# New order of early weight loads, row chunks and last pieces, and the gates' bank finished first

**Profiler page.** One profiled execution on the slowest core, in us unless ns is written; L12 is line 12 of the kernel. 1 busy time (PEld: TensorE's weight loads), 2 busy tenths in 40 slices (PEclk: granted clock), 3 DMA queues, 4 the chain that ended last, 5 costly groups with the idle time before them and its releaser, 6 DMA issues.

```text
span 1122.9 us, 12964 instructions
## 1 busy us (share of the span) xinstructions
PE 1058.7 (94%) x5146; PEld 448.4 (40%) x5146; DVE 279.2 (25%) x640; ACT 172.7 (15%) x285; POOL 8.5 (1%) x29
## 2 busy tenths in 40 slices
PE   9999999999999999999999888888999999998987
PEld 7866676544434343453333222222333333332322
DVE  3643455333222222331211111111111111111111
ACT  3532344300000000000100000000000000000001
POOL 1000000000000000000000000000000000000000
PEclk9999999999999999999999999998999999999999
DMA  9594227799999999999999999999999999999996
GB/s 336 97 348 179 75 104 297 292 407 387 423 430 429 428 426 429 429 431 431 431 432 428 430 431 430 432 432 430 432 430 431 419 431 430 432 431 425 428 428 255
DMA packets 37785, 427.45 MB, mean 381 GB/s; under 512 B 6227, under 2 KB 8372, under 8 KB 17908
## 3 DMA queue, kind: packets, MB, share of 16 engines
q1 hardware_dynamic: 35444, 426.34, 91.3%
q10 hardware_dynamic: 2304, 0.59, 0.2%
HBM read 424.29 MB, written 2.62 MB: 380 GB/s over the span
## 4 chain that ended last, share of the span: by engine, by line
PE 63%; DMA 31%; DVE 3%; issue 1%; SPq 0%; DVEq 0%; POOL 0%; POOLq 0%
PE bank L1876 22%; DMA store<-in_w_down_dram 16%; DMA store<-in_w_gate_up_dram 15%; PE bank L1923 15%; PE bank L1458 5%; PE bank L1467 4%; PE bank L1657 4%; PE bank L1797 3%; PE bank L1531 2%; PE bank L1859 2%; PE bank L1806 2%; PE bank L1892 1%; DVE flow L1318 1%; DVE flow L1321 1%; DVE flow L1308 1%
## 5 line engine op out<-in xcount | busy, mean ns | idle before, releaser
L1876 PE MATMUL bank<-store,flow 128*64 128x512 f32 x2048 | 449.4, 595 | 2.6 <-DMA store<-in_w_gate_up_dram 2.6
L1923 PE MATMUL bank<-store,flow 128*64 128x512 f32 x1008 | 237.1, 623 | 29.5 <-DMA store<-in_w_down_dram 15.7
L1876 PEld LDWEIGHTS bank<-store,flow 128*64 128x64 f32 x2048 | 143.8, 137 | 303.0 <-issue 292.6
L1307 DVE TENSOR_SCALAR flow<-bank 128x512 f32<-128x512 f32 x32 | 22.1, 692 | 643.0 <-PE bank L1876 643.0
L1923 PEld LDWEIGHTS bank<-store,flow 128*64 128x64 f32 x1008 | 73.9, 143 | 171.7 <-issue 146.8
L822 ACT ACTIVATE flow<-flow 128x512 f32<-128x512 f32 x32 | 20.1, 630 | 493.0 <-DVE flow L1307 493.0
L1806 PE MATMUL bank<-qkT 64*128 64x512 f32 x248 | 61.8, 615 | 0.0
L838 ACT COPY qkT<-bank 128x512 f32<-128x512 f32 x31 | 18.2, 586 | 267.0 <-PE bank L1923 267.0
L1458 PE MATMUL bank<-store 128*128 128x512 f32 x128 | 57.2, 595 | 0.0
L1467 PE MATMUL bank<-store 128*128 128x256 f32 x192 | 42.7, 380 | 0.8 <-issue 0.8
L1892 PE MATMUL bank<-ident,flow 128*128 128x128 f32 x128 | 20.5, 283 | 22.7 <-DVE flow L1318 22.7
(11 more groups left out here) (322 smaller groups left out, 614.7 us busy)
## 6 DMA issues: line engine op xcount, KB each, us to landing
store<-in_w_gate_up_dram SPq DMA_DIRECT2D x38, 4096.0 KB, 26.3
store<-in_w_down_dram SPq DMA_DIRECT2D x62, 2048.0 KB, 18.6
store<-in_w_gate_up_dram SPq DMA_DIRECT2D x51, 2048.0 KB, 15.4
store<-in_w_in_dram SPq DMA_DIRECT2D x6, 2048.0 KB, 21.8
store<-in_w_out_dram SPq DMA_DIRECT2D x1, 4096.0 KB, 19.1
store<-in_w_in_dram SPq DMA_DIRECT2D x2, 1024.0 KB, 9.0
store<-in_w_gate_up_dram SPq DMA_DIRECT2D x2, 1024.0 KB, 6.8
bias_by_distance<-flow SPq DMA_DIRECT2D x1, 1536.0 KB
```

What stands on the lines that cost most here:

```text
L1876: ins = mm(dst[SLOTS * hf:SLOTS * (hf + 1), :], rows[:, c:c + SLOTS], store[:, slot_at(k, odd) + c0:slot_at(k, odd) + c0 + 512], start=Fal ...
L1923: ins = mm(dst[SLOTS * hf:SLOTS * (hf + 1), :], turned[:, c:c + SLOTS], w[:, hf * 512:(hf + 1) * 512], start=f == 0, stop=f == KT - 1)
```

**Timings so far.**

| | before |
|---|---|
| median of three runs | 1124.37 us (1123.99 to 1124.92) |
| profiled execution, its time | 1124.64 us |
| profiled execution, its span | 1122.9 us |
| TensorE busy | 1058.7 us (94%) |
| VectorE busy | 279.2 us (25%) |
| ScalarE busy | 172.7 us (15%) |
| HBM read | 424.29 MB, 380 GB/s over the span |
| chain of work that ended last | PE 63%, DMA 31%, DVE 3% |
| mean granted TensorE clock | 0.986 |
| TensorE on one chunk beside block 1 (timeline: 16 pairs of matmuls, 0.22 us apart) | 3.6 us |
| TensorE's waits for VectorE in block 3, before and behind the turning of the activation | 0.91 us, 0.78 us |

**Reference program.**

```python
def expert_block(args):
    xblk, e = args
    gu = xblk @ w_gu[e] + b_gu[e]
    gate = jnp.minimum(gu[:, :D_FF], SWIGLU_LIMIT)
    up = jnp.clip(gu[:, D_FF:], -SWIGLU_LIMIT, SWIGLU_LIMIT)
    act = (up + 1.0) * gate * jax.nn.sigmoid(SWIGLU_ALPHA * gate)
    return act @ w_dn[e] + b_dn[e]
yb = lax.map(expert_block, (xb, blk_expert)).reshape(p_rows, d)
out = jnp.zeros((t + 1, d), jnp.float32).at[buf_tok].add(yb.astype(jnp.float32) * buf_gate[:, None])
```

**Modification.** Five things change. The order of the early loads is written out, and the second half of expert 2's down weights goes to the buffer `extra`. The chunks go with blocks 1, 3, 5, 7, 8, 9 instead of 1, 2, 4, 6, 8, 9, both halves behind the transpose of the activation, and block 0 has an order of its own. The last expert's down weights come in five pieces instead of four. In the gate and up product, the last two k are done for bank 4 first and then for bank 5; VectorE and ScalarE take bank 4 at that point, and the product with the sigmoid comes before the up half. In the last two blocks the activation is turned into bank 6, and the last gate and up product does not wait for its copy.

```diff
@@ -23,6 +23,8 @@
 LIMIT, ALPHA = 7.0, 1.702
 FINE_BLOCKS = 10
 LATE_BLOCKS, LAST_ORDER = 20, 24
+
+END_PIECES = (0, 2, 4, 6, 7)
 TABLE_BLOCK = 12
 SLOTS = 64
 MASKED = -1e30
...
@@ -470,19 +472,28 @@
                     sp.wait_ge(wdn_used, 2 * m + (2 * off + hf - 1))
                     sp.dma_start(tile_dst(4 + hf), expert_tile(bass.ds(e, 1), 4 + hf)).then_inc(ld_tile[4 + hf], 16)
 
-            def load_early(m):
-
+            def load_rows(m):
                 for i in range(4):
                     sp.wait_ge(wgu_used, 4 * m + i - 3)
                     sp.wait_ge(ld_tile[i], 16 * m + 16)
                     sp.dma_start(tile_dst(i, (m + 1) % 2), expert_tile(slice(m + 1, m + 2), i)).then_inc(ld_tile[i], 16)
-                for hf in range(2):
-
-                    if (m, hf) == (2, 0):
-                        continue
-                    e = m if hf else 2
-                    sp.wait_ge(wdn_used, 2 * m if hf else 1)
-                    sp.dma_start(tile_dst(4 + hf), expert_tile(slice(e, e + 1), 4 + hf)).then_inc(ld_tile[4 + hf], 16)
+
+            def load_early():
+
+
+                load_rows(1)
+                sp.wait_ge(wdn_used, 1)
+                sp.dma_start(tile_dst(4), expert_tile(slice(2, 3), 4)).then_inc(ld_tile[4], 16)
+                sp.wait_ge(wdn_used, 2)
+                sp.dma_start(tile_dst(5), expert_tile(slice(1, 2), 5)).then_inc(ld_tile[5], 16)
+                load_rows(2)
+                sp.wait_ge(wdn_used, 3)
+                sp.dma_start(extra[:], expert_tile(slice(2, 3), 5)).then_inc(ld_extra, 16)
+                sp.wait_ge(wdn_used, 4)
+                sp.dma_start(tile_dst(5), expert_tile(slice(3, 4), 5)).then_inc(ld_tile[5], 16)
+                load_rows(3)
+                sp.wait_ge(wdn_used, 5)
+                sp.dma_start(tile_dst(4), expert_tile(slice(3, 4), 4)).then_inc(ld_tile[4], 16)
 
             def load_block(m, e, e_next, down_at, whole, off=0, tiled=None):
 
...
@@ -508,9 +519,8 @@
 
 
             sp.wait_ge(consts, 20)
-            load_early(1)
-            load_early(2)
-            with sp.Fori(3, FINE_BLOCKS - 1) as b:
+            load_early()
+            with sp.Fori(4, FINE_BLOCKS - 1) as b:
                 load_block(b, b, b + 1, 2, False)
             with sp.Fori(FINE_BLOCKS - 1, LATE_BLOCKS) as b:
                 load_block(b, b, b + 1, 2, True)
...
@@ -535,10 +545,10 @@
             odd = sp.value_load(parity[0:1, bass.ds(three_less + 1, 1)], min_val=0, max_val=1)
             dst, src = [tile_dst(i, odd) for i in range(2)], [expert_tile(bass.ds(e_last, 1), 4 + i) for i in range(2)]
             sp.wait_ge(wgu_used, 4 * three_less + 6)
-            sp.dma_start(dst[0], src[0]).then_inc(ld_end[0], 16)
-            for i, (f, n) in enumerate(((0, 2), (2, 1), (3, 1))):
-                c = slice(f * D, (f + n) * D)
-                sp.dma_start(dst[1][:, c], src[1][:, c]).then_inc(ld_end[1 + i], 16)
+            for i, f in enumerate(END_PIECES):
+                half, last = f // 4, (END_PIECES + (KT,))[i + 1] - f
+                c = slice(f % 4 * D, (f % 4 + last) * D)
+                sp.dma_start(dst[half][:, c], src[half][:, c]).then_inc(ld_end[i], 16)
             for t in range(T):
                 sp.wait_ge(out_left, t + 1)
                 sp.dma_start(out[0, t * P:(t + 1) * P, 0:512], hx[:, t, 0:512]).then_inc(st_out, 16)
...
@@ -1290,10 +1300,12 @@
                     else:
                         xs.mark(dve.tensor_tensor(sorted_half(chunk, half), src, w2, ALU.mult))
 
-            def expert_block(b, last=False, chunk=None, beside=None):
+            def expert_block(b, last=False, chunk=None, beside=None, turned=bank[4]):
                 if chunk is not None:
                     choose(chunk)
 
+                if not isinstance(b, int) or b:
+                    dve.wait_ge(SGT_psum, b)
                 for t in range(T):
                     ins = dve.tensor_scalar(SG[:, t, :].rearrange("p (a s) -> p a s", a=2),
                                             iota_p[:, 0:SLOTS].unsqueeze(1).to_broadcast([P, 2, SLOTS]),
...
@@ -1303,29 +1315,31 @@
                 if beside is not None:
                     beside()
 
+
+                dve.wait_ge(gate_psum, b + 1)
+                dve.tensor_scalar(gt, bank[4][:], LIMIT, None, ALU.min).then_inc(g_min, 1)
+                dve.wait_ge(g_min, b + 1)
+                dve.wait_ge(sig_ready, b + 1)
+                dve.tensor_tensor(sg, gt, sg, ALU.mult).then_inc(up_step, 1)
                 dve.wait_ge(wgu_used, 4 * b + 4)
-                dve.tensor_scalar(gt, bank[4][:], LIMIT, None, ALU.min).then_inc(g_min, 1)
                 dve.tensor_scalar(up, bank[5][:], LIMIT, -LIMIT, ALU.min, ALU.max).then_inc(up_step, 1)
-                dve.wait_ge(up_step, 2 * b + 1)
-                dve.wait_ge(g_min, b + 1)
-                dve.scalar_tensor_tensor(out=up, in0=up, scalar=1.0, in1=gt, op0=ALU.add,
-                                         op1=ALU.mult).then_inc(up_step, 1)
+                dve.wait_ge(up_step, 2 * b + 2)
+                dve.scalar_tensor_tensor(out=gt.rearrange("q (c r) -> q r c", c=4),
+                                         in0=up.rearrange("q (r c) -> q r c", c=4), scalar=1.0,
+                                         in1=sg.rearrange("q (r c) -> q r c", c=4), op0=ALU.add,
+                                         op1=ALU.mult).then_inc(act_ready, 1)
                 if not last:
                     dve.tensor_copy(oh_cur, oh4[:, bass.ds(b + 1, 1)].to_broadcast([P, SLOTS])
                                     ).then_inc(oh_ready, 1)
-                dve.wait_ge(up_step, 2 * b + 2)
-                dve.wait_ge(sig_ready, b + 1)
-                dve.tensor_tensor(gt.rearrange("q (c r) -> q r c", c=4), up.rearrange("q (r c) -> q r c", c=4),
-                                  sg.rearrange("q (r c) -> q r c", c=4), ALU.mult).then_inc(act_ready, 1)
                 dve.wait_ge(actT_psum, b + 1)
-                dve.tensor_copy(actT_last if last else actT, bank[4][:]).then_inc(actT_ready, 1)
+                dve.tensor_copy(actT_last if last else actT, turned[:]).then_inc(actT_ready, 1)
                 if chunk is not None:
                     sorted_rows(chunk)
 
             expert_block(0, beside=first_chunk)
             sorted_rows(0)
             for b in range(1, FINE_BLOCKS):
-                expert_block(b, chunk={1: 1, 2: 2, 4: 3, 6: 4, 8: 5, 9: 6}.get(b))
+                expert_block(b, chunk={1: 1, 3: 2, 5: 3, 7: 4, 8: 5, 9: 6}.get(b))
             choose(7)
             sorted_rows(7)
             dve.wait_ge(held, 2)
...
@@ -1379,8 +1393,9 @@
 
             expert_block(TABLE_BLOCK, beside=later_tables)
             two_less = dve.value_load(nbl[0:1, MAXB + 1:MAXB + 2], min_val=N_EXP - 2, max_val=NB_MAX - 2)
-            with dve.Fori(TABLE_BLOCK + 1, two_less + 1) as b:
+            with dve.Fori(TABLE_BLOCK + 1, two_less) as b:
                 expert_block(b)
+            expert_block(two_less, turned=bank[6])
             expert_block(two_less + 1, last=True)
             for t in range(T):
                 dve.wait_ge(acc_done, 2 * t + 1)
...
@@ -1871,10 +1886,16 @@
                         pe.wait_ge(first_ready, b + 1)
                     elif k == (4 if early else 0):
                         pe.wait_ge(xgT_ready, b + 1)
-                    c = (k % 4) * P + (k // 4) * SLOTS
-                    for dst, hf, c0 in order:
-                        ins = mm(dst[SLOTS * hf:SLOTS * (hf + 1), :], rows[:, c:c + SLOTS],
-                                 store[:, slot_at(k, odd) + c0:slot_at(k, odd) + c0 + 512], start=False, stop=k == KT - 1)
+
+                    parts = {KT - 2: (), KT - 1: [(j, q) for q in (order[:2], order[2:]) for j in (k - 1, k)]}
+                    for j, quarters in parts.get(k, [(k, order)]):
+                        c = (j % 4) * P + (j // 4) * SLOTS
+                        for dst, hf, c0 in quarters:
+                            ins = mm(dst[SLOTS * hf:SLOTS * (hf + 1), :], rows[:, c:c + SLOTS],
+                                     store[:, slot_at(j, odd) + c0:slot_at(j, odd) + c0 + 512], start=False,
+                                     stop=j == KT - 1)
+                        if j == KT - 1 and quarters[0][0] is bank[4]:
+                            ins.then_inc(gate_psum, 1)
                     if k % 2:
                         ins.then_inc(wgu_used, 1)
                     if k in beside:
...
@@ -1886,19 +1907,18 @@
                     ins = tp(dst[:, t * P:(t + 1) * P], SG[:, t, :], ident[:])
                 ins.then_inc(SGT_psum, 1)
 
-            def turn_act(b):
+            def turn_act(b, dst=bank[4]):
                 pe.wait_ge(act_ready, b + 1)
                 for c in range(4):
-                    ins = tp(bank[4][:, c * P:(c + 1) * P], gt[:, c * P:(c + 1) * P], ident[:])
+                    ins = tp(dst[:, c * P:(c + 1) * P], gt[:, c * P:(c + 1) * P], ident[:])
```

(56 more changed lines are left out.)

**Outcome.** The edit hardly moved the run time (-0.24%).

| | before | after |
|---|---|---|
| median | 1124.91 us (20 runs) | 1122.28 us (20 runs) |
| profiled execution, its time | 1124.64 us | 1121.43 us |
| profiled execution, its span | 1122.9 us | 1119.5 us |
| mean granted TensorE clock | 0.986 | 0.986 |

The ratio is 0.9976, interval [0.9969, 0.9982]. The change gains 2.6 us; 4.6 us were forecast.

A forecast was written before the change was run, and what follows sets the result against it. The prediction took the expert weight stream, 430 GB/s from about 310 us to 1106 us, as the bound. It summed 2.5 + 0.5 + 0.3 + 1.3 = 4.6 us, from 1124.4 to 1119.8 us, 8 in 10 between 1117.6 and 1121.9.

The forecast's parts named there:

- the early holes: Load stream before 310 us: less idle DMA time, 2.5 us at 269 to 275, 0.5 at 239, 0.3 in small dips.
- the hole at 269 to 275 us: Loads around one lone tile between two groups of row tiles: expert 2's down weights, issued sooner, close it, 2.5 us.
- small dips: Load stream near 280 and 297 us: 0.3 us gained.
- The release: Block 3's first row tiles: freed some 3 us sooner as a 3.6 us chunk leaves block 2, so the lead is kept.
- The first hole: Loads at 239 to 242 us, lacking 1.5 us: shrinks by only 0.5 us, a half chunk standing between block 0's down halves.
- The last pieces: Last down product: finer pieces let TensorE start with 1 MB instead of waiting 1.35 us for the first half, 1.3 us gained.
- The gates' bank: Sigmoid and product beside the matmuls: at most removes waits for VectorE like block 3's 0.91 and 0.78 us, worth nothing by itself.
- The last two blocks: Last block's earlier gate and up product: saves TensorE 2 us but then meets the same bytes; nothing added to the sum.
- The slower way: Lead lost again at a release and last blocks, packed closer, at a lower clock: near 1127 us; slower given 0.03.

**Why the prediction was wrong.**

**The main cause of the measured gain.** The stream of expert weights decides, and the new order of the early loads brought it 1.7 us ahead; the finer last pieces give the rest, about 1 us. Here and below, bytes are ahead by the time that their surplus over the kernel before takes at 430 GB/s. With the early loads alone put back the kernel took 1125.48 us beside 1124.82 of before, so that all of the gain was gone and the bytes were 0.8 us behind instead of 1.7 us ahead. With the four last pieces alone put back it took 1124.67 us beside the same 1124.82. The five pieces alone, in the kernel before, gained 1.0 us by the ratio of medians, 0.9991 (1124.24 beside 1125.46). 1.7 + 1.0 = 2.7 us, and 2.63 us were measured; both shares carry an uncertainty of about 1 us, so that the sum comes out this close is in part luck. The early loads were not added alone to the kernel before, and the moved chunks and the new order of the last two blocks were not undone alone, so what these do by themselves is not shown.

**What bounds the kernel.** The forecast took DMA at 430 GB/s for the bound behind 310 us, and only holes before 310 us and the tail for gains. The traces bear this out: between 350 and 1080 us the lead of the changed kernel over the old one stayed between 1.4 and 1.8 us. Blocks with a chunk made 0.8 us shorter by another order of transposes brought no time (ratio to the kernel before 0.9978 against 0.9976).

**The step that failed: the early holes, 3.3 us forecast, 1.7 us measured.** The forecast closed the hole at 269 to 275 us (2.5 us), took 0.5 us off the one at 239 us and 0.3 us off small dips, and argued that the lead is kept because block 2 loses a chunk of 3.6 us, so that block 3 frees its first weights some 3 us sooner. The closing worked for the most part: 0.8 us of the 2.5 us is left, and at 300 us the bytes were 2.8 us ahead. The release failed. It came at 302.88 us, before at 303.75, so 0.87 us sooner and not 3. Block 2 became 2.6 us shorter (25.65 us instead of 28.22), but block 1 became 0.95 us longer (29.17 instead of 28.22) and block 0 0.3 us, and the load was issued 4.4 us behind the first matmul of block 3 instead of 4.0, for which no run gives the cause. A chunk in the old order stood where TensorE would else wait for the activation; in the new order, with both half chunks behind the activation's transpose, an idle time of 0.30 us (VectorE) and one of 0.51 us, for which the trace names no engine, lie open in block 1. With the gate matrix turned first beside a chunk block 1 took 28.4 us, so 0.8 us of the 0.95 come from that order.

A queue that has been fed sooner needs its next release sooner too; this one ran dry behind 305 us (0.8 us) and behind 323 us (0.5 us), and 1.1 us of the lead was gone at 350 us. With 12 of the 16 pairs of matmuls of block 1's chunk left out, 2.7 us of TensorE work, the release came 2.4 us sooner, these holes closed, and the bytes stayed 3.2 us ahead to 1080 us. That run shows how the lead was lost. It does not show that the lost lead is what the time lacks: with the bytes where the forecast had them, that kernel took 1121.70 us beside 1125.46 of before (ratio 0.9971 [0.9958, 0.9983]), a gain of 3.3 us [1.9 to 4.7] and only 0.5 us more than the changed kernel's. The forecast counted each microsecond of bytes as one of time; by the middle of the interval a third of the added 1.5 us arrived, and whether the rest is noise or a loss at the end stays open.

Reordering TensorE inside blocks 0 and 1 (both down halves of block 0 together, the gate matrix turned first beside a chunk) did not help, because block 3's release did not move: what block 1 gained, 0.8 us, block 0 lost in a wait of 1.2 us for its sorted rows.

**The time and the range.** 1122.28 us lies 0.4 us above the range of 1117.6 to 1121.9 us. The median of the kernel before was 1124.37 us over the three executions that the forecast started from and 1124.91 us over twenty, so the range was missed by less than this reference moved; the gain, 2.6 us instead of 4.6, is the firmer comparison.

**The first hole.** 0.5 us less was forecast at 239 us. That hole closed fully (421 GB/s), and one of 0.9 us opened behind 245 us; the sums of the windows up to 269 us put the changed kernel 0.4 us ahead there, so the size was right and the place was not.

**The last pieces.** 1.3 us were forecast, 1.0 us [0 to 1.9] came when they were added to the kernel before, and about 2.2 us [1 to 3.4] were lost when they were taken from the changed kernel; in the traces of that pair 0.9 us is left for them, once the 1.3 us by which the two executions differ ahead of the last loads is taken off. The forecast holds against all three. It took the 1.35 us wait for the first half as removed and saw no wait behind it; there is one of 0.3 to 0.4 us, for the third piece (slices 4 and 5 of the down product's eight).

**The gates' bank.** The forecast gave the bank that is finished first no worth, since it only shortens TensorE's waits in a stage held by bytes. In a kernel that keeps the new order of transposes and chunks this is wrong: with both banks finished together it took 1128.62 us beside 1124.82 of before. There a block with one chunk lasts 30.1 us and block 9, with two chunks, 34.1 us, while the bytes of a block take 29.3 us. Over blocks 3 to 9 TensorE needed 208.0 us against 204.8 us of bytes, and the stream lost 3.4 us near 515 us; with the early bank it needed 201.2 us and lost 0.3 us there. So in the changed kernel the early bank pays for the chunks that now stand together behind the activation. Chunk 2 had to leave block 2: its sorted rows are written into the place where the buffer `extra` now holds expert 2's down weights. What the early bank is worth in the kernel before, no run shows.

**The last two blocks.** The forecast expected the earlier gate and up product of the last block to save TensorE 2 us and to meet the same bytes. The trace agrees: in the changed kernel TensorE waits four times for weights from 1090 us on, 2.4 us in all, before 1.35 us.

**The slower way.** The forecast named a lower clock for the last blocks. The mean granted clock stayed at 0.986, and between 1080 and 1100 us it was 1.00, before 0.91. The other half of it, the lead lost at a release, is what did happen, in part.

**What to carry to other kernels.**

A hole in a stream of loads is closed only if the next release is moved as well: list the releases behind the hole, with their times in both orders, before counting the hole as won. In a byte-bound stage TensorE's time is free only up to the bytes, summed over a run of blocks and not block by block: here blocks 3 to 9 cost nothing at 201.2 us against 204.8 us of bytes, although the longest took 33.1 us against 29.3, and 208.0 us cost more than the whole change gained. Undoing parts one at a time showed losses of 3.4, 2.2 and 7.5 us for a change of 2.6 us, so single removals cannot be added up; adding a part alone to the old kernel is the other half of the reading.

**What was not expected of the hardware.**

The rate of the loads does not drop at once when the last weights run out. The last windows of the kernel before, first, and of the changed kernel (us, busy time and instructions of PE, PEld, DVE, ACT, POOL, then the granted clock, the DMA share and GB/s):

```profile
1106.00:1108.00 2.00, 1.61 (x8) 0.74 (x10) 0.00 (x0) 0.00 (x0) 0.00 (x0) 1.00 1.00 408
1108.00:1110.00 2.00, 2.00 (x12) 0.84 (x10) 0.00 (x0) 0.00 (x0) 0.00 (x0) 1.00 0.64 258
1110.00:1112.00 2.00, 2.00 (x13) 0.71 (x10) 0.00 (x0) 0.00 (x0) 0.00 (x0) 1.00 0.09 37
```

```profile
1104.00:1106.00 2.00, 2.00 (x12) 0.59 (x10) 0.00 (x0) 0.25 (x1) 0.00 (x0) 1.00 0.99 406
1106.00:1108.00 2.00, 1.61 (x10) 0.42 (x8) 0.00 (x0) 0.00 (x0) 0.00 (x0) 1.00 0.66 268
1108.00:1110.00 2.00, 2.00 (x12) 0.61 (x10) 0.00 (x0) 0.00 (x0) 0.00 (x0) 1.00 0.22 88
```

In the changed kernel the mean share of the 16 DMA engines falls to 0.66 and then 0.22 over some 3 us while the last pieces are still awaited, and the piece for f 4 and 5 (slices 4 and 5 of the last down product's eight) landed at 1107.39, when the rate had been falling for over a microsecond. With 12 of the 16 pairs of matmuls of the row chunk beside block 1 left out, the fall began two microseconds sooner still (0.73 at 1104 to 1106, 0.40 and 0.03 behind it), and of the 1.5 us by which its bytes were further ahead only 0.95 us reached the last product. The Trainium skill, page "DMA: Bandwidth & Descriptors", section "Queues, rings and completion order", says that one copy is split over up to 16 rings, one on each DMA engine. The falling share would fit a last piece whose parts end at different moments; no run here shows a single engine, so this stays an argument.

Two executions whose programs are the same up to the last loads, of the changed kernel and of the one with the last weights in four pieces again, started TensorE on the last row tile of the next to last block 852.3 and 853.6 us behind the first load of expert 2 (1070.58 - 218.30 and 1072.54 - 218.92). So single profiled executions differ by over a microsecond in such landings, half of what this change gained; the sizes in time above rest on the medians, and the traces show where the holes are.
